# Splitting the first two feed-forward weight tiles during the last expert down product

## The edit

Three things change in the opening of the first feed-forward block. Its first two gate tiles get hi and lo places of their own, and are split whole ahead of the last down step in every queue (before: in halves, after YH and between the norms). The last down product runs column half by column half, and the results are sent back in that order, so YH of half 0 waits for half of the product only. Block 0 runs through both gate tiles, the second cut in two around the transposes of block 1; before, block 0 and block 1 ran the first tile, and the second followed. The later row load waits for a gate product since a new place overlaps its row.

```diff
 def schedule_opening(S, feed, tail):
...
-    S.extend(tail[:n])
-    S.extend([("hi", u, 0), ("hi", u, 1)])
-    S.extend(("back", *q[1:4], home[q[2:4]]) for q in tail[n:])
-    added(0)
+    S.extend(tail[:at])
+    own = len(S)
+    S.extend([("hi", u), ("lo", u), ("hi", u + 1), ("lo", u + 1)])
+    S.extend(tail[at:n])
+    S.extend(("back", NP - 1, tb, c, home[tb, c]) for c in range(2) for tb in range(NB))
+    added(0, 0)
+    added(1, 0)
+    added(0, 1)
     S.append(("half", "ffn1", 0))
-    added(1)
-    S.extend([("normed", "ffn1", 0), ("half", "ffn1", 1), ("rooted", "ffn1", 1), ("lo", u, 0)])
+    added(1, 1)
+    S.extend([("normed", "ffn1", 0), ("half", "ffn1", 1), ("rooted", "ffn1", 1)])
     S.extend(turn_steps("ffn1", 0, 4))
-    S.extend([("lo", u, 1), ("mm", key, 0, 0, u), ("scaled", "ffn1", 1), ("hi", u + 1, 0), ("hi", u + 1, 1), ("lo", u + 1, 0)])
-    S.extend(turn_steps("ffn1", 1, 4))
-    S.extend([("lo", u + 1, 1), ("mm", key, 0, 1, u)])
-    added(2)
-    S.extend(norm_steps("ffn1", 2))
-    added(3)
+    added(2, 0)
+    added(2, 1)
+    S.extend([("mm", key, 0, 0, u), ("scaled", "ffn1", 1), ("half", "ffn1", 2)])
+    added(3, 0)
+    added(3, 1)
+    S.extend([("normed", "ffn1", 2), ("mm", key, 1, 0, u + 1, 0, 2), ("turn_rows", "ffn1", 1, 4), ("mm", key, 1, 0, u + 1, 2, 4),
+              ("turned", "ffn1", 1, 4), ("mm", key, 0, 1, u)])
...
+        head = [(at("hi_a", 112, [128, 2048], F32R), at("lo_a", 134, [128, 2048], F32R)),
+                (at("hi_b", 80, [128, 2048], F32R), at("lo_b", 21, [128, 2048], F32R))]
...
-            pool.wait_ge(main.p, ("back", NP - 1, 3, 1))
+            pool.wait_ge(p_mm, (("ffn1", "g", 0, 0), 1, 3))
             row("n2")
...
+                if i == NP - 1:
+                    for c in range(2):
+                        for j in range(4):
+                            w = loaded("d", i, j // 2)
                             for q in range(2):
...
+                        x.then_inc(*m.p(("d", i, c)))
...
-                act.wait_ge(m.p, ("d", i, 1))
                 for h in range(2):
+                    act.wait_ge(m.p, ("d", i, h if i == NP - 1 else 1))
                     e.activation(YH[:, h, :], PS[:, b + h, :], ACT.Copy, scale=ws[:, i % 8:i % 8 + 1]).then_inc(*m.a(("YH", i, h)))
```

More of the change, by code:

```diff
@@ L583, in schedule_opening, with added @@
     n = tail.index(next(q for q in tail if q[:3] == ("combine", NP - 1, 0)))
+    at = tail.index(next(q for q in tail if q[:2] == ("down", NP - 1)))
     home = {(0, 0): 4, (0, 1): 5, (1, 0): 0, (1, 1): 1, (2, 0): 6, (2, 1): 7, (3, 0): 2, (3, 1): 3}
     u, key = feed.first, ("ffn1", "g", 0, 0)
-    def added(tb):
-        S.extend(("added", *q[1:4], home[q[2:4]]) for q in tail[n:] if q[2] == tb)
-    S.extend(tail[:n])
-    S.extend([("hi", u, 0), ("hi", u, 1)])
-    S.extend(("back", *q[1:4], home[q[2:4]]) for q in tail[n:])
-    added(0)
+    def added(tb, c):
+        S.append(("added", NP - 1, tb, c, home[tb, c]))
+    S.extend(tail[:at])
[6 more added lines that the diff above has]
+    added(0, 1)
     S.append(("half", "ffn1", 0))
-    added(1)
-    S.extend([("normed", "ffn1", 0), ("half", "ffn1", 1), ("rooted", "ffn1", 1), ("lo", u, 0)])
+    added(1, 1)
+    S.extend([("normed", "ffn1", 0), ("half", "ffn1", 1), ("rooted", "ffn1", 1)])
     S.extend(turn_steps("ffn1", 0, 4))
-    S.extend([("lo", u, 1), ("mm", key, 0, 0, u), ("scaled", "ffn1", 1), ("hi", u + 1, 0), ("hi", u + 1, 1), ("lo", u + 1, 0)])
-    S.extend(turn_steps("ffn1", 1, 4))
-    S.extend([("lo", u + 1, 1), ("mm", key, 0, 1, u)])
-    added(2)
-    S.extend(norm_steps("ffn1", 2))
-    added(3)
+    added(2, 0)
[5 more added lines that the diff above has]
+              ("turned", "ffn1", 1, 4), ("mm", key, 0, 1, u)])
     feed.split = 2
-    return n
+    done = tail[at:n] + [q for q in S[own:] if q[0] in ("back", "added")]
+    tail[n:] = done[n - at:]
+    return own, done
 def first_gate_ffn(S, feed, pre, order):
@@ L613, in first_gate_ffn @@
     if pre == "ffn1":
-        for ui, i in [(1, a), (1, b)] + rest:
+        for ui, i in [(1, b)] + rest:
             if (ui, i) == (1, b):
@@ L1079, in raw_done, with place_ffn @@
             return split_events(u)
-        def place_ffn(first, n, loads, at_raw, at_hl):
+        def place_ffn(first, n, loads, at_raw, at_hl, own=()):
             held = []
@@ L1092, in place_ffn @@
                 u = U[first + j]
-                u.hi, u.lo = hi[j % 2], lo[j % 2]
-                u.hl_free = at_hl[j] if j < 2 else [U[first + j - 2].done]
+                u.hi, u.lo = own[j] if j < len(own) else (hi[j % 2], lo[j % 2])
+                u.hl_free = at_hl[j] if j < len(at_hl) else [U[first + j - 2].done]
                 if u.src is None:
@@ L1122, in program @@
         for u in p2:
-            u.done = (main.p, u.key)
+            u.done = (main.p, ("d", NP - 1, 1) if u.key[:2] == ("d", NP - 1) else u.key)
         for j, u in enumerate(p4):
@@ L1142, in program @@
             u.raw_free = moe_first[j] if j < NU else [p2[j - NU].done]
-        r2 = [[[u.done for u in p2 if u.slot == i][-1]] for i in range(10)]
-        place_ffn(first3, len(p3), l3, [r2[3], r2[4], r2[5], r2[0]], [r2[6] + r2[8], r2[7] + r2[9]])
+        r2 = [[[u.done for u in p2 if u.slot == i][-1]] for i in range(NU)]
+        place_ffn(first3, len(p3), l3, [r2[3], r2[4], r2[5], r2[0]],
+                  [r2[12] + r2[2], [(main.p, ("cols", NP // GP - 1, 7))] + r2[1], r2[6] + r2[8], r2[7] + r2[9]], head)
         r3, h3 = raw_ends(l3), ends(first3, len(p3), 2, lambda u: [U[u].done])
@@ L1164, in program @@
         experts_tail.insert(1 + next(j for j, q in enumerate(experts_tail) if q[:2] == ("turn_h", NP - 1)), ("table",))
-        n = schedule_opening(joint, feed3, experts_tail)
-        opening = [q for q in joint[n:] if q[0] not in ("back", "added")]
+        n, done = schedule_opening(joint, feed3, experts_tail)
+        opening = [q for q in joint[n:] if q not in done]
         feed3.steps = after
@@ L1428, in down @@
                 taken(b + 1)
[L1429 to L1433, removed]
-                            for q in range(2):
-                                x = e.matmul(PS[64 * q:64 * q + 64, b + c, :], HT[:, j, 64 * q:64 * q + 64],
-                                             w[q][:, jj * D + c * 512:jj * D + c * 512 + 512], start=j == 0, stop=j == 3)
-                    x.then_inc(*m.p(("d", i, h)))
+                if i == NP - 1:
+                    for c in range(2):
+                        for j in range(4):
+                            w = loaded("d", i, j // 2)
+                            for q in range(2):
+                                f = j % 2 * D + c * 512
+                                x = e.matmul(PS[64 * q:64 * q + 64, b + c, :], HT[:, j, 64 * q:64 * q + 64], w[q][:, f:f + 512],
+                                             start=j == 0, stop=j == 3)
+                        x.then_inc(*m.p(("d", i, c)))
+                else:
+                    for h in range(2):
+                        w = loaded("d", i, h)
+                        for jj in range(2):
+                            j = 2 * h + jj
+                            for c in range(2):
+                                for q in range(2):
+                                    x = e.matmul(PS[64 * q:64 * q + 64, b + c, :], HT[:, j, 64 * q:64 * q + 64],
+                                                 w[q][:, jj * D + c * 512:jj * D + c * 512 + 512], start=j == 0, stop=j == 3)
+                        x.then_inc(*m.p(("d", i, h)))
                 for c in range(2):
```

## The program it belongs to

```python
# end of the first layer
def expert_block(args):
    xb, e = args
    h = jax.nn.silu(xb @ w_gate[e]) * (xb @ w_up[e])
    return h @ w_down[e]
y_rows = y_blocks.reshape(P, D) * row_w[:, None]
moe = jax.ops.segment_sum(y_rows, row_tok, num_segments=T + 1)[:T]
x = x + moe
# start of the second layer
x = x + 0.5 * swiglu_ffn(rmsnorm(x, ffn1_norm[l]), ffn1_w_gate[l], ffn1_w_up[l], ffn1_w_down[l])
```

## Where the time went without the edit

| what | value |
|---|---|
| time, median of 3 | 1793.76 us (1792.69 to 1794.32) |
| profiled execution, its own time | 1792.76 us |
| its span | 1790.9 us |
| TensorE busy | 1745.2 us (97%) |
| VectorE busy | 923.6 us (52%) |
| ScalarE busy | 604.2 us (34%) |
| last down product (32 matmuls) starts | 871.80, busy 7.09 us |
| block 0 normed, its transposes start | 886.06 |
| low half tile in the chain, ahead of block 0's remainder | 1.12 us |
| first gate matmul starts | 888.64 |
| block 2's transposes start | 899.49 |
| TensorE's wait for block 3's norm | 1.14 us, ends at 904.48 |

### One profiled run, no edit

One profiled execution on the slowest core, in us unless ns is written; L12 is line 12 of the kernel. 1 busy time (PEld: TensorE's weight loads), 2 busy tenths in 40 slices (PEclk: granted clock), 3 DMA queues, 4 the chain that ended last, 5 costly groups with the idle time before them and its releaser, 6 DMA issues.

```text
span 1790.9 us, 20597 instructions
## 1 busy us (share of the span) xinstructions
PE 1745.2 (97%) x8596; PEld 1280.0 (71%) x8596; DVE 923.6 (52%) x1339; ACT 604.2 (34%) x938; POOL 12.5 (1%) x22
## 2 busy tenths in 40 slices
PE   7999999989999999999899999999999999999998
PEld 6878888875545454544478888887877888888886
DVE  5768865643323232323545736635487435736634
ACT  4556335442111111111333423324355423423322
POOL 0000000000000000000000000000000000000000
PEclk9999999999999999999999999999999999999999
DMA  6222225547999999999822241333311232241331
GB/s 218 89 71 71 95 83 177 192 187 291 421 421 422 421 420 421 421 421 421 315 96 71 71 153 58 107 105 100 124 60 36 81 131 71 71 153 59 107 105 59
DMA packets 93315, 331.16 MB, mean 185 GB/s; under 512 B 6192, under 2 KB 15552, under 8 KB 68512
## 3 DMA queue, kind: packets, MB, share of 16 engines
q1 hardware_dynamic: 88928, 318.33, 46.8%
q0 software_dynamic: 1984, 7.25, 1.2%
q10 hardware_dynamic: 2304, 4.20, 0.6%
HBM read 323.46 MB, written 6.29 MB: 184 GB/s over the span
## 4 chain that ended last, share of the span: by engine, by line
PE 91%; DVE 5%; ACT 3%; issue 0%; DMA 0%; SPq 0%; DVEq 0%; ACTq 0%
PE PS L1412 12%; PE PS L1526 10%; PE PS L1527 10%; PE PS L1528 10%; PE PS L1435 6%; PE PS L1522 6%; PE PS L1524 6%; PE PS L1523 6%; PE PS L1496 3%; PE PS L1497 3%; PE PS L1495 3%; PE PS L1383 2%; PE PS L1384 2%; PE PS L1445 2%; PE PS L1600 2%; PE PS L1446 2%
## 5 line engine op out<-in xcount | busy, mean ns | idle before, releaser
L2223 DVE TENSOR_TENSOR lo<-raw,hi 128x1024 fp32r<-128x1024 f32 (+2 forms) x151 | 255.3, 1695 | 312.8 <-ACT hi L1822 309.6
L1822 ACT CAST hi<-raw 128x1024 fp32r<-128x1024 f32 (+2 forms) x153 | 218.2, 1435 | 303.5 <-PE PS L1528 111.9
L1526 PE MATMUL PS<-xh_ffn,hi 128*128 128x512 f32 x576 | 225.0, 391 | 0.9 <-DVE SG L2440 0.9
L1528 PE MATMUL PS<-xh_ffn,lo 128*128 128x512 f32 x576 | 224.2, 389 | 0.0
L1527 PE MATMUL PS<-xl_ffn,hi 128*128 128x512 f32 x576 | 224.1, 389 | 0.0
L1526 PEld LDWEIGHTS PS<-xh_ffn,hi 128*128 128x128 f32 x576 | 108.1, 188 | 23.6 <-issue 1.3
L1528 PEld LDWEIGHTS PS<-xh_ffn,lo 128*128 128x128 f32 x576 | 108.1, 188 | 22.5
L1527 PEld LDWEIGHTS PS<-xl_ffn,hi 128*128 128x128 f32 x576 | 108.2, 188 | 22.1
L1412 PE MATMUL PS<-raw,XG 128*64 128x512 f32 x352 | 117.1, 593 | 0.0
L2191 DVE TENSOR_TENSOR HF<-SG,PS 128x512 f32<-128x512 f32 x16 | 17.5, 1091 | 164.2 <-PE PS L1412 164.2
L2198 DVE SCALAR_TENSOR_TENSOR YL<-PS,SM,YH 128x512 fp32r<-128x512 f32 x32 | 22.6, 746 | 147.0 <-ACT YH L1805 147.0
(11 more groups left out here) (488 smaller groups left out, 3629.6 us busy)
## 6 DMA issues: line engine op xcount, KB each, us to landing
raw<-in_w_in SPq DMA_DIRECT2D x26, 1024.0 KB, 5.1
rawz<-in_w_down_experts SPq DMA_DIRECT2D x25, 1024.0 KB, 11.0
raw<-in_w_up_experts SPq DMA_DIRECT2D x24, 1024.0 KB, 16.2
raw<-in_w_gate_experts SPq DMA_DIRECT2D x20, 1024.0 KB, 16.2
raw<-in_ffn_w_down SPq DMA_DIRECT2D x20, 1024.0 KB, 5.0
rawz<-in_w_up_experts SPq DMA_DIRECT2D x19, 1024.0 KB, 19.5
raw<-in_w_down_experts SPq DMA_DIRECT2D x16, 1024.0 KB, 12.7
rawz<-in_w_gate_experts SPq DMA_DIRECT2D x16, 1024.0 KB, 14.1
```

What stands on the lines that cost most here:

```text
L1526: e.matmul(o, h[:, kk, c], xh[:, k, :], start=s0, stop=False)
L1528: x = e.matmul(o, l[:, kk, c], xh[:, k, :], start=False, stop=s1)
L1822: e.copy(q.hi[:, a:b], q.raw[:, a:b]).then_inc(*a_hi((u, 0) if part == 0 else u))
L2223: e.tensor_tensor(q.lo[:, a:b], q.raw[:, a:b], q.hi[:, a:b].bitcast(F32), ALU.subtract).then_inc(*v_lo(key))
```

## A guess before measuring

No engine was taken as full; a ScalarE, VectorE and TensorE chain sets the pace, through when YL is written. 4.0 + 0.3 - 0.6 - 1.1 = +2.6 us, about +3.0 with VectorE: 1796.8 us, range 1793.6 to 1799.0.

## Timing with the edit

Run time stayed within half a per cent, up by 0.17%.

The changed kernel takes 1797.08 us (median of 20 runs, 1795.4 to 1800.42), the kernel before 1794.12 us in the 20 runs beside it. The ratio is 1.0017, 95% interval 1.0011 to 1.0024: slower by 3.0 us, with an interval that excludes no change. The profiled execution has a span of 1795.1 us against 1790.9 us.

A forecast was written before the change was run, and what follows sets the result against it.

The forecast's parts named there:

- YL 4.0 us later: Before the first back matmul: second gate tile's low part ends near 883.9, so that matmul starts near 884.6, 4.0 us later.
- 0.3 us later: After the first back matmul: column order brings block 0's second half about 0.3 us later.
- The savings: After the first back matmul: about 0.6 us less to the first gate matmul and 1.1 us of TensorE waits back.
- the low half tile ahead of block 0's remainder: Before the first gate matmul: 1.12 us of the chain no longer ahead of the remainder, about 0.6 us saved.
- Block 0 running both tiles while block 1 is turned: First gate product: TensorE has second-tile matmuls meanwhile; 1.1 us back from the 1.06 us wait and smaller half-tile waits.
- the wait for block 3's norm: First gate product: this TensorE wait of 1.14 us was claimed to stay.
- The few tenths that the forecast added for a fuller VectorE: On top of the +2.6 us sum: a few tenths more for VectorE, giving about +3.0 us.
- The down columns finishing sooner buy nothing: Last down product: finishing columns sooner gains nothing, as ScalarE reaches YH late.
- The other side named: Gate tiles usable by about 877, YL on time, only savings remain: 1792.4 us; no separate chance given.

## Review

### Why the prediction was right

The forecast was 1796.8 us within 1793.6 to 1799.0, likelier unchanged within 0.2% than slower; measured 1797.08 us, slower by 0.17% (0.11 to 0.24%).

**The main cause.** The change put the casts and subtractions of two 1 MB weight tiles ahead of the eviction of the last down product (YH, YL) in the in-order lists of ScalarE and VectorE, but the tiles landed only 3.9 and 6.6 us after that product's start. The product ends 7.1 us after its start; the second tile's cast ran from 6.6 to 8.5 us and its subtraction on VectorE up to 10.75 us, with half of the product in PSUM since about 3.8 us, so YL was written 10.75 us after the product's start instead of 7.99. With only a quarter of each tile loaded, and the casts and subtractions unchanged, YL was back at 7.94 us and the kernel took 1793.03 us. With the second tile's split alone moved back behind YL, YL stood at 7.90 us and the kernel took 1793.86 us. The late data, not the casts and subtractions as such, is the loss. It reaches the time by two ways: the delay itself, of which the savings below leave about 1.0 us, and a lower TensorE clock behind the longer wait.

**The step "YL 4.0 us later" had the right mechanism and was too large.** It measured 2.8 us (883.42 against 880.59 for the first back matmul). The sum took landings of 13.0 and 10.1 us from the profile of before; in the changed kernel they are 12.0 and 9.1 us. It also counted the second from 869.65, where its issue ends, and not from 869.28, where it begins, which is 0.3 us. So the tiles were usable 1.0 and 1.2 us earlier than reckoned. That nothing waited for the tiles before is not the reason for the longer landings: with the column order alone nothing waited for them either, and they took 11.8 and 8.9 us. The six profiles of later kernels that load whole tiles to the old places, the changed kernel's among them, show 11.7 to 12.0 and 8.6 to 9.1 us; why the profiled execution of before took 1 us more stays open.

**The step from the first back matmul to block 0's transposes, "0.3 us later", was mis-sized because TensorE's clock was left out.** It measured +2.15 us. Behind the 4.46 us wait, from 0.6 us after its end, the granted clock was 0.50 (1.2 GHz) for 3.4 us, and back matmuls took 0.43 us each instead of 0.23. With 20 useless matmuls in the wait, the clock stayed at 1.00 and the stretch took 5.91 us instead of 7.62: 1.7 us was the clock, and 0.4 us is left for the column order (forecast 0.3). The Trainium skill, in "TensorE: Matmul & The Clock Gate", section "HAM oscillation — how this bites in real kernels", describes a kernel whose TensorE waits for a DMA between groups of matmuls and then starts the next group throttled, and advises an order of work that keeps it warm. The traces agree: granted clock 0.50 behind the wait (here from the third back matmul on), 1.00 with the wait filled.

**The savings came in about as forecast.** Without the low half tile ahead of block 0's remainder the first gate matmul came 0.42 us sooner after the transposes (forecast 0.6). Block 0 running both tiles while block 1 is turned saved 1.36 us (forecast 1.1), and the wait for block 3's norm stayed, 1.14 us in both. Another 0.5 us came off the rest of the gate product, not forecast; 0.33 us of it is a gap that TensorE had behind the first part of the up product before and does not have now. The few tenths that the forecast added for a fuller VectorE don't show in any interval.

**Forecast and result agree to 0.3 us partly by luck**: the delay was put 1.2 us too large, 0.4 us was added for VectorE that didn't come, and the clock step of 1.7 us was left out. Over the runs the clock seems to make up most of the net loss: at the same mean granted clock of 0.993 the changed kernel takes 1796.06 us and the one before 1795.43 us, about 0.6 us apart.

**"The down columns finishing sooner buy nothing" was right for this kernel.** Alone, on the kernel before, the column order let YL's first half be written 4.55 us after the product's start and block 0's transposes start 1.1 us sooner, but the median stayed at 1794.36 us. In its profile a stretch of slow matmuls at the first gate product took the gain back; as that was the longest of its 11 executions, it isn't shown that this is what happened in the median.

**The other side named, tiles usable by about 877 and a time of 1792.4 us, did not occur**: the second tile was usable at 878.5. With a quarter of each tile loaded they were usable by 873.5 and 874.3, and the time was 1793.03 us.

### What to carry to other kernels

Work that can fill a wait must have its data by the start of that wait: look up the landing of each load before moving its consumer ahead of an eviction in an in-order queue, since the eviction inherits the load's lateness. With the DMA queue full (394 GB/s here), issuing the loads 6.0 and 7.5 us earlier didn't help; fewer bytes did (1793.03 us), and so did splitting only the tile that was there (1793.86 us). Price a TensorE wait that grows to some 4 us at more than its length (4.46 us cost 1.7 us more here), and don't count a gain of one or two microseconds in a chain of short waits before the granted clock behind it has been looked at. Look where the profiled execution lies among its kernel's runs before two profiles are subtracted.

### What the runs showed that was not expected

- The half clock moves rather than goes. All profiles but that of before have a stretch of it between the last down product and 899 us. It set in during or just behind the wait for YL in the four where that wait is 3.96 to 4.89 us (884.0 to 887.4 in the changed kernel), and it stood on the first gate matmuls where the wait was filled, where the second tile was moved back, with a quarter of each tile and with the column order alone. In the profile of before, the granted clock was 1.00 from 872 to 930, with waits of 1.70, 1.33, 1.48 and 1.06 us; the column order makes the second of these, ahead of block 0's transposes, 1.9 to 2.2 us. Whether that wait is what brings the slow stretch was not tested, and since that profile is of a short execution (1792.76 us), it isn't shown that the kernel before usually keeps the full clock here.
- Loads issued 6.0 and 7.5 us earlier into a queue moving 394 GB/s were ready 1.1 us later, and made the down product wait 0.51 us for its own weights.
- Holding back 2 MB of later loads in the same queue made the earlier ones land only 0.33 and 0.50 us sooner.
